# Reordered first loads and tile-by-tile rounding of normalized inputs in a two-layer encoder kernel

## What was changed

- The load queue takes the first two weight blocks around the constants: input, block 0, constants, block 1, layer parameters, bucket table, then block 2 onward.
- A matrix of ones for the first norm is set in the tile gs by GpSimd; TensorE does eight products with it ahead of the first sums of squares. The wait of TensorE for the constants comes behind these sums.
- Block 0 of layer 0 is split into high and low ahead of the first root, no longer between the scaled tiles.
- At all three places ScalarE makes the highs of the normalized tiles one tile at a time, and VectorE alternates two scaled tiles with the low of that pair.
- TensorE does the two products with the high of each tile as soon as that high is there, and the products with the two lows of a pair behind them. In the dense part this is a new function, first_up.

```diff
+WARM = 8
...
         @block.sync
         def _(sp):
             sp.dma_start(h[:, :, :], x).then_inc(s_x, 16)
+            load_block(sp, 0, wm[0, 0])
+            sp.dma_start(cst[:, :], cst_in).then_inc(s_cst, 16)
+            load_block(sp, 1, wm[0, 1])
+            sp.dma_start(pk[:, :], pk_in[0]).then_inc(s_pk, 16)
             sp.dma_start(onehot_sb, onehot).then_inc(s_relL, 16)
-            sp.dma_start(cst[:, :], cst_in).then_inc(s_cst, 16)
-            sp.dma_start(pk[:, :], pk_in[0]).then_inc(s_pk, 16)
             def load_ple(l, used):
                 for j in range(PLE_BLOCKS):
...
                     skip_block(sp, j, used(j))
             for l in range(DEPTH):
-                for j in range(MIX_BLOCKS):
+                for j in range(0 if l else 2, MIX_BLOCKS):
                     if j < RING:
                         used = ple_used(l - 1, j) if l and j < PLE_BLOCKS else None
                     else:
...
             def norm_sum(k, j):
                 pe.wait_ge(s_sq, k * KT + (j + 1))
-                m = pe.matmul(bank(7, 0, SEQ), con("ones"), mix[:, j, :], start=j == 0, stop=j == KT - 1,
-                              skip_group_check=True)
+                m = pe.matmul(bank(7, 0, SEQ), con("ones") if k else gs[:, 0, 0:P], mix[:, j, :], start=j == 0,
+                              stop=j == KT - 1, skip_group_check=True)
                 if j == KT - 1:
                     m.then_inc(s_ms, 1)
...
                     for k in range(KT):
                         if k % 4 == 0:
                             pe.wait_ge(s_ed, l * (2 * EARLY_BLOCKS) + (k // 4 + 1))
-                        if k % 2 == 0:
+                        pe.wait_ge(s_eih, l * KT + (k + 1))
+                        for half in range(2):
+                            hi, lo = weights(0, k, half * P, P)
+                            for w in (hi, lo):
+                                pe.matmul(bank(half, 0, SEQ), w, xhi[:, k, :], start=k == 0 and w is hi, stop=False,
+                                          skip_group_check=True)
+                        if k % 2:
                             pe.wait_ge(s_eil, l * 4 + (k // 2 + 1))
-                        for half in range(2):
-                            m = three(bank(half, 0, SEQ), weights(0, k, half * P, P), (xhi[:, k, :], xlo[:, k, :]),
-                                      k == 0, k == KT - 1)
-                            if k == KT - 1:
-                                m.then_inc(s_pj, 1)
+                            for q in (k - 1, k):
+                                for half in range(2):
+                                    m = pe.matmul(bank(half, 0, SEQ), weights(0, q, half * P, P)[0], xlo[:, q, :],
+                                                  start=False, stop=q == KT - 1, skip_group_check=True)
+                                    if q == KT - 1:
+                                        m.then_inc(s_pj, 1)
                 def product(dst, j, operands, first):
...
+                def first_up():
+                    for u in range(4):
+                        pe.wait_ge(s_wl, u + 1)
+                        for k in (2 * u, 2 * u + 1):
+                            pe.wait_ge(s_xh, k + 1)
+                            for t in range(4):
+                                col = (k % 2) * 512 + t * P
+                                pe.matmul(bank(t, 0, SEQ), whi[:, u, col:col + P], xhi[:, k, :], start=k == 0,
+                                          stop=False, skip_group_check=True)
+                                pe.matmul(bank(t, 0, SEQ), wlo[:, u, col:col + P], xhi[:, k, :], start=False,
+                                          stop=False, skip_group_check=True)
+                        pe.wait_ge(s_xl, u + 1)
+                        for k in (2 * u, 2 * u + 1):
+                            for t in range(4):
+                                col = (k % 2) * 512 + t * P
+                                m = pe.matmul(bank(t, 0, SEQ), whi[:, u, col:col + P], xlo[:, k, :], start=False,
+                                              stop=k == KT - 1, skip_group_check=True)
+                        m.then_inc(s_wu, 1)
                 def up(c, slot, units):
-                    if c is not None:
-                        pe.wait_ge(s_hm, c)
+                    pe.wait_ge(s_hm, c)
                     for u in range(4):
                         pe.wait_ge(s_wl, units + (u + 1))
                         for k in (2 * u, 2 * u + 1):
-                            if slot == 0 and c is None and k % 2 == 0:
-                                pe.wait_ge(s_xl, u + 1)
                             for t in range(4):
                                 col = (k % 2) * 512 + t * P
                                 m = three(bank(t, 0, SEQ), both(whi, wlo, slice(None), (slot + u) % SLOTS,
...
                                       first and half == 0 and m_ % 2 == 0, last and half == 1)
                         m.then_inc(s_wu, 1)
-                up(None, 0, 0)
+                first_up()
                 up(1, 4, 4)
                 down(0, 2, 8, 0, first=True)
                 with pe.Fori(0, (DENSE_CHUNKS - 3) // 2) as i:
...
             pe.sem_inc(s_wu, SLOTS)
             passes = pe.alloc_register("passes_pe")
-            pe.wait_ge(s_cst, 16)
+            pe.wait_ge(s_one, 1)
+            for j in range(WARM):
+                pe.matmul(bank(6, 0, SEQ), gs[:, 0, 0:P], gs[:, 0, :], start=True, stop=True)
             for j in range(KT):
                 norm_sum(0, j)
+            pe.wait_ge(s_cst, 16)
             for l in range(DEPTH):
                 project(l)
                 fnet(l)
...
                 def early_highs(j):
                     early_high(l, j)
-                def input_highs(first, last):
-                    for k in range(first, last):
-                        act.wait_ge(s_xn, l * (2 * KT) + (2 * k + 2))
-                        act.activation(xhi[:, 2 * k:2 * k + 2, :], xn[:, 2 * k:2 * k + 2, :],
-                                       ACT.Copy).then_inc(s_eih, 1)
-                if l == 0:
-                    early_highs(0)
-                    input_highs(0, 2)
+                def input_highs():
+                    for k in range(KT):
+                        act.wait_ge(s_xn, l * (2 * KT) + (k + 1))
+                        act.activation(xhi[:, k, :], xn[:, k, :], ACT.Copy).then_inc(s_eih, 1)
+                if l:
                     early_highs(1)
-                    input_highs(2, 4)
+                    input_highs()
                 else:
+                    input_highs()
                     early_highs(1)
-                    input_highs(0, 4)
                 early_highs(2)
                 act.wait_ge(s_pk, l * 16 + 16)
                 for pair in range(2):
...
                     high(units, first, u, r, j + (first % 2 + u) // 2)
             def dense():
-                for k in range(4):
-                    act.wait_ge(s_xn, KT + 2 * k + 2)
-                    act.activation(xhi[:, 2 * k:2 * k + 2, :], xn[:, 2 * k:2 * k + 2, :], ACT.Copy).then_inc(s_xh, 1)
+                for k in range(KT):
+                    act.wait_ge(s_xn, KT + k + 1)
+                    act.activation(xhi[:, k, :], xn[:, k, :], ACT.Copy).then_inc(s_xh, 1)
                 highs(2, 2, 6, MIX_ROUNDS, 1)
                 def chunk(c, par_, n, units, r, j, first=False):
...
             act.wait_ge(s_x, 16)
             for j in range(KT):
                 square(None, j)
+            early_high(0, 0)
             for l in range(DEPTH):
                 norm_root(l * 2)
                 project(l)
...
                 def input_low(k):
-                    dve.wait_ge(s_eih, l * 4 + (k + 1))
+                    dve.wait_ge(s_eih, l * KT + (2 * k + 2))
                     dve.tensor_tensor(xlo[:, 2 * k:2 * k + 2, :], xn[:, 2 * k:2 * k + 2, :],
                                       xhi[:, 2 * k:2 * k + 2, :], ALU.subtract).then_inc(s_eil, 1)
-                norm_scale(l * 2)
-                norm_out(l * 2, 0, 4)
                 if l == 0:
                     early_low(l, 0)
-                input_low(0)
-                norm_out(l * 2, 4, 6)
-                input_low(1)
-                norm_out(l * 2, 6, 8)
-                input_low(2)
-                input_low(3)
+                norm_scale(l * 2)
+                for k in range(4):
+                    norm_out(l * 2, 2 * k, 2 * k + 2)
+                    input_low(k)
                 for j in range(1, 5):
                     early_low(l, j)
                 dve.wait_ge(s_pk, l * 16 + 16)
...
             def dense():
                 def input_low(k):
-                    dve.wait_ge(s_xh, k + 1)
+                    dve.wait_ge(s_xh, 2 * k + 2)
                     dve.tensor_tensor(xlo[:, 2 * k:2 * k + 2, :], xn[:, 2 * k:2 * k + 2, :], xhi[:, 2 * k:2 * k + 2, :],
                                       ALU.subtract).then_inc(s_xl, 1)
-                norm_out(1, 0, 4)
```

(11 more changed lines are left out.)

## The computation

```python
for l in range(DEPTH):
    xn  = rmsnorm(h, norm_mix[l])            # sums of squares over 1024 features
    u   = xn @ w_in[l]                       # the projection for all mixers
    ...
    h   = h + mixed @ w_out[l]
    xn  = rmsnorm(h, norm_ffn[l])
    if l % 2 == 0:
        h = h + swiglu(xn, ffn_w1[l // 2], ffn_w3[l // 2], ffn_w2[l // 2])
    else:
        h = h + moe_swiglu(xn, moe_router[l // 2], moe_w1[l // 2], moe_w3[l // 2], moe_w2[l // 2])
    h = h + jax.nn.sigmoid(h @ ple_gate[l]) * (p[l] @ ple_proj[l])
out = rmsnorm(h, final_norm)
```

## Where the time went without the edit

| what | value |
|---|---|
| median of three runs | 2162.3 us |
| the profiled execution | 2162.01 us, span 2159.8 us |
| TensorE busy | 2103.2 us (97%) |
| VectorE busy | 1684.3 us (78%) |
| ScalarE busy | 1321.2 us (61%) |
| chain that ended last | PE 95%, DVE 2%, ACT 1%, DMA 1% |
| mean granted TensorE clock | 0.987 |

### Profiler output for the unedited kernel

How to read it: one execution, slowest core, us unless ns; L and a number is a source line. 1 busy time by engine, 2 the same in 40 slices (tenths; PEclk the granted TensorE clock), 3 DMA queues, 4 the chain that set the end, 5 groups by cost and what they waited for, 6 DMA issues and landing times.

```text
span 2159.8 us, 36991 instructions
## 1 busy us (share of the span) xinstructions
PE 2103.2 (97%) x13480; PEld 1885.4 (87%) x13480; DVE 1684.3 (78%) x2376; ACT 1321.2 (61%) x1852; POOL 23.9 (1%) x44
## 2 busy tenths in 40 slices
PE   6999999899998999999899999999999999999997
PEld 6999999899998999999878888888888888888886
DVE  3998866654556998766588888998888898888884
ACT  4545654544445455654477777777777777777773
POOL 0000100000000000100000000000000000000000
PEclk9999999999999999999899999999999999999998
DMA  6534436355354434443389899998989889899981
GB/s 248 175 134 147 141 148 234 137 195 190 120 197 164 174 117 161 156 179 134 138 315 365 333 347 338 356 359 333 362 334 349 342 342 372 324 355 337 342 311 69
DMA packets 74964, 533.17 MB, mean 247 GB/s; under 512 B 8655, under 2 KB 8655, under 8 KB 11000
## 3 DMA queue, kind: packets, MB, share of 16 engines
q1 hardware_dynamic: 72620, 525.04, 64.0%
q0 software_dynamic: 2048, 6.29, 1.6%
q10 hardware_dynamic: 204, 0.54, 0.1%
HBM read 530.74 MB, written 1.10 MB: 246 GB/s over the span
## 4 chain that ended last, share of the span: by engine, by line
PE 95%; DVE 2%; ACT 1%; DMA 1%; issue 0%; SPq 0%; DVEq 0%; ACTq 0%
PE ps L876 28%; PE ps L878 28%; PE ps L877 28%; PE ps L553 4%; PE ps L1041 1%; PE ps L1070 1%; PE ps L830 1%; PE ps L858 1%; PE ps L742 1%; PE ps L845 1%; PE ps L559 1%; DVE xn L1690 1%; DVE rstd L1684 0%; DMA ring<-w_ple 0%; DMA constants_sb<-constants 0%; DVE wlo L2080 0%
## 5 line engine op out<-in xcount | busy, mean ns | idle before, releaser
L2080 DVE TENSOR_TENSOR wlo<-ring,whi 128x1024 fp32r<-128x1024 f32 x746 | 873.1, 1221 | 144.1 <-ACT whi L1512 143.6
L1512 ACT ACTIVATE whi<-ring 128x1024 fp32r<-128x1024 f32 x746 | 749.5, 1055 | 142.2 <-PE ps L878 131.5
L876 PE MATMUL ps<-whi,xhi 128*128 128x512 f32 (+1 forms) x1160 | 439.3, 379 | 0.8 <-DVE xlo L2206 0.8
L878 PE MATMUL ps<-whi,xlo 128*128 128x512 f32 (+1 forms) x1160 | 429.4, 370 | 0.0
L877 PE MATMUL ps<-wlo,xhi 128*128 128x512 f32 x904 | 356.9, 395 | 0.0
L876 PE MATMUL ps<-xhi,whi 128*128 128x256 f32 x1024 | 293.5, 287 | 19.3 <-DVE xlo L1712 12.8
L877 PE MATMUL ps<-xlo,whi 128*128 128x256 f32 x1024 | 288.9, 282 | 0.0
L878 PE MATMUL ps<-xhi,ring_lo 128*128 128x256 f32 x928 | 262.0, 282 | 0.0
L878 PEld LDWEIGHTS ps<-whi,xlo 128*128 128x128 f32 x1160 | 219.0, 189 | 40.4
L876 PEld LDWEIGHTS ps<-whi,xhi 128*128 128x128 f32 x1160 | 219.4, 189 | 35.5 <-DVE xlo L2206 1.2
L876 PEld LDWEIGHTS ps<-xhi,whi 128*128 128x128 f32 x1024 | 196.2, 192 | 22.2 <-issue 12.3
(11 more groups left out here) (281 smaller groups left out, 3703.4 us busy)
## 6 DMA issues: line engine op xcount, KB each, us to landing
ring<-w_experts SPq DMA_DIRECT2D x340, 1024.0 KB, 5.2
ring<-w_mixers SPq DMA_DIRECT2D x114, 1024.0 KB, 4.9
ring<-w_dense SPq DMA_DIRECT2D x33, 1024.0 KB, 4.8
ring<-w_ple SPq DMA_DIRECT2D x10, 1024.0 KB, 4.8
bias<-bias_rows POOLq DMA_DIRECT2D x8, 256.0 KB, 6.5
cvfa<-bias_rows POOLq DMA_DIRECT2D x8, 256.0 KB, 5.2
constants_sb<-constants SPq DMA_DIRECT2D x1, 1048.0 KB, 8.0
h<-x_in SPq DMA_DIRECT2D x1, 1024.0 KB, 5.6
```

Of the source, the lines that this page charges most:

```text
L876: pe.matmul(dst, lhs[0], rhs[0], start=first, stop=False, skip_group_check=True)
L878: return pe.matmul(dst, lhs[1], rhs[0], start=False, stop=last, skip_group_check=True)
L1512: act.activation(whi[:, slot, :], ring[:, j % RING, lo:lo + UNIT], ACT.Copy).then_inc(s_wh, 1)
L2080: dve.tensor_tensor(wlo[:, slot, :], ring[:, j % RING, lo:lo + UNIT], whi[:, slot, :], ALU.subtract).then_inc(s_wl, 1)
```

## A guess before measuring

TensorE (97% busy) was taken to bound the kernel, so only its waits at the three norms could give time. Layer 0 -3.6, dense -1.0 and layer 1 +0.1 made -4.5 us: 2157.8 us, range 2155.0 to 2161.0.

## Timing with the edit

The edit hardly moved the run time (-0.28%).

The kernel takes 2156.5 us (median of 8 runs, 2154.84 to 2157.81) against 2162.5 us for the kernel before in the same comparison. The ratio is 0.9972, 95% interval [0.9963, 0.9981]: 6.0 us or 0.28% faster, somewhere between 4 and 8 us. The profiled execution took 2154.84 us with a span of 2152.8 us. TensorE is busy for 98% of it, and the mean granted clock is 0.988.

What follows compares the result with a forecast made beforehand.

Steps and rivals of the forecast that it cites:

- Two of the forecast's steps: Layer 0 start: block 1 starts near 26.4 us, 3.6 us saved; layer 1: block 1's first low at 665.6, 0.1 lost.
- this path: Start of layer 0: VectorE starts near 11.4 us, first high product near 17.4, block 1 near 26.4; 3.6 us saved.
- two of its terms: Layer 0 start: constants land some 1.8 us later, near 11.4; a pair takes 2.07 us on VectorE, 8.3 for four.
- The dense part: Dense norm: first product 0.95 us after the first scaled tile instead of 2.4; about 1 us saved.
- The forecast stall for the low of weight unit 2: Dense part: lows of weight units 2 and 3 come later, so products stall shortly near 434 us.
- Layer 1: Norm of layer 1: inputs end at 664.4 us, block 1's first low at 665.6, against 665.4 before; 0.1 us lost.
- the step that failed: Pair time on VectorE: 0.84 for two tiles, about 0.5 wait for the second high, 0.72 low; 2.07 us.
- The feared slower outcome: First blocks of dense and layer 1: half clock costs 5 and 2 us, about 2167 us; slower 0.08.

Runs made afterwards that it cites:

- The new start alone: New order of loads, ones set on the chip with eight early products, split ahead of the root, against the kernel before: 2157.33 us, ratio 0.9981.
- The highs first alone: Highs tile by tile and products on highs first at all three norms, loads, ones and split as before, against the kernel before: 2159.87 us, ratio 0.9990.

## Looking back

### Why the prediction was right, and where it was off

The kernel went from 2162.5 to 2156.5 us, ratio 0.9972 [0.9963, 0.9981]; forecast were 2157.8 us with a range of 2155 to 2161. That is 6.0 us gained (4 to 8) where 4.5 were forecast. Two of the forecast's steps came out larger in the profiles, by 1.3 us at the start and by 0.5 in layer 1; the interval is too wide to tell their sum of 1.8 from the 1.5 measured.

**The main cause** is the start of layer 0. Before, the first sums of squares waited for the ones in the constants (from 9.67 us), and VectorE, which makes the scaled tiles and the lows and, with ScalarE, the root, had its first instruction at 15.20 us. With the ones set on the chip the sums end at about 10.9 us, and VectorE starts at 10.76, when the constants land; the second weight block then starts at 25.22 us and not at 30.15. The new start alone, with highs and lows in pairs as before, took 2157.33 us, by the ratio 4.1 us faster than the kernel before [1.9 to 6.3], which took 2161.77 us in that comparison. Its parts need each other: with the old order of loads the whole change took 2159.91 us, as ScalarE then got the first weight block at 13.1 us instead of 8.1; with the ones from the constants, and no early products, it took 2159.61 us, as VectorE then waited 3.8 us for the sums. Whether the old order of loads would do with the first block split behind the root, as before, was not tried.

**The forecast named this path** (constants, lows of block 0, root, tiles, lows of block 1) and gave it 3.6 us. The path was right and two of its terms were too long: it measured 4.9. The constants landed at 10.76 and not at 11.4, so moving a 1 MB block ahead of them and a 0.2 MB table behind them cost 1.1 us (9.67 to 10.76) and not 1.8. That is 0.64 of the 1.3 us. A pair of tiles takes 1.96 us on VectorE and not 2.07, mostly as the low holds it for 0.61 us (17.08 to 17.69) and not 0.72, which makes 0.4 over four pairs. From the landing to the first scaled tile it was 4.96 us and not 5.1, and block 1 had started at 30.15 before the change and not at 30.0, 0.15 each. The Trainium skill, "DMA: Bandwidth & Descriptors", section on queues, rings and completion order, says that each DMA engine consumes a queue's descriptors in ring order. The traces agree: in the whole change with the old order of loads the constants land at about 9.5 us and block 0 behind them at 13.1; with block 0 ahead of them it is at ScalarE by 8.1 and they land at 10.7.

**The dense part was forecast to gain 1.0 us and did.** There are eight profiles: of the kernel before, of the kernel after and of the six runs with a part of the change alone or without a part. From the reciprocal of the dense norm to TensorE's first product behind the first gate it is 18.6 us in the six with the products on highs first (18.55 to 18.62), and 19.65 and 19.83 in the two without. The forecast stall for the low of weight unit 2 is there, 0.99 us. The first product comes 1.34 us closer to the first scaled tile (1.08 us behind it instead of 2.42), and after the stall and the slower pairs 1.0 of it is left.

**Layer 1 was forecast to lose 0.1 us, and here the forecast missed.** From the reciprocal of its norm (654.26 us before, 646.90 after) to the first product of the second weight block it is 10.94 us and not 11.34, so 0.4 us is gained. That product, before and after:

```profile
665.60 0.28 PE L876 MATMUL ps<-xhi,whi 128*128 128x256 f32 x1
```

```profile
657.84 0.39 PE L887 MATMUL ps<-xhi,whi 128*128 128x256 f32 x1
```

The forecast had this block wait for its first low from VectorE until 11.34 us after the reciprocal. In two of the other profiles with this order (the one with the old order of loads and the one without early products) TensorE does wait for that low, 0.40 us, but until 10.93: the step that failed is again the time of a pair, 0.11 us too long four times. The six profiles with this order lie between 10.93 and 11.28 us, the two without at 11.29 and 11.34. Where it is more than 10.94, TensorE itself comes last, as it starts 1.3 us earlier and then runs at half clock for longer (5.5 and 6.0 us, against 3.1 before).

**The highs first alone** took 2159.87 us, by the ratio 2.2 us faster than the 2161.77 us of the kernel before [0 to 4.1]. With the 4.1 of the start this makes 6.3, against 6.0 for both, so the two halves add up within their intervals.

**Two parts of the change give no time by themselves.** Without the eight early products the kernel took 2156.27 us and the first product came at 16.75 us instead of 16.80: the sums were slower (5.14 us against 3.62), but VectorE took the variance at 13.0 in both, behind the lows of block 0. With those lows moved back behind the first two scaled tiles it took 2155.4 us, and the second block started 0.4 us earlier: VectorE works through the same list from 10.7 us on, in either order.

**The feared slower outcome did not come.** The forecast's strongest way to a slower kernel was that broken-up products keep the clock at half through the first blocks of the dense part and of layer 1, at 0.213 us a product instead of 0.117. In layer 1 a part of it came: from its first product on, TensorE ran at half clock for 5.1 us against 3.1 before, and the second block still started earlier. In the dense part it was 3.4 us against 5.7. At the start of layer 0, windows over TensorE in the profile of the kernel after, with busy time, instructions, granted clock and DMA:

```profile
15.00:17.00 2.00, 0.20 (x1) 0.50 1.00 389
17.00:19.00 2.00, 2.00 (x10) 0.50 0.99 410
19.00:20.00 1.00, 1.00 (x7) 0.50 1.07 442
20.00:22.00 2.00, 2.00 (x19) 0.99 1.01 418
22.00:24.00 2.00, 2.00 (x17) 1.00 1.00 418
24.00:26.00 2.00, 1.25 (x10) 1.00 0.48 156
```

The clock is at half (1.2 GHz) where TensorE had idled ahead of the first product and rises to full (2.4 GHz) near 20.0 us, 3.2 us after it, against 4.2 before the change (22.58 to 26.77). At half clock the twelve products of a pair of tiles need some 2.6 us (12 times 0.213, an estimate), longer than the 1.96 us in which a pair comes, so they run without gaps; the only idle time that the profile shows from there to block 1 is 0.75 us, for the first low of that block. The Trainium skill, "TensorE: Matmul & The Clock Gate", Part 1 on the clock gate, says that the clock has these two levels and that one kernel shows a different number of slow products from run to run. The windows agree on the two levels (0.50 and 1.00); with one profile of each kernel, the second is not shown. Among the eight kernels the half-clock stretch around the start of the dense part is 6.8 us long in three and 3.4 in the others; the two with the old order of products are among the three, so the change may have a part in it.

What stays open is the split of the last microsecond. The profiled executions differ by 7.1 us, of which 4.9 lie ahead of block 1 of layer 0 and 0.9 in the dense part and the rest of that layer. The remainder is a half-clock stretch that the profile of before has in the mixers of layer 0 (1.5 us) and that of after in those of layer 1 (1.0 the other way, with the 0.4 us gained at that layer's norm in it), and 0.7 us in the experts, where the change does nothing and the eight profiles scatter from 1093.2 to 1097.9 us.

### What to carry to other kernels

At the head of a kernel, follow the engine that makes the first operands rather than the first matmul: list what it has to do, find what its first instruction waits for, and move that load, or set the constant on the chip. Removing that idle time was worth about twice as much as letting the matmuls start on the first half of their operands (4.1 us against 2.2, with intervals that overlap), because the start of the next block still hung on the same engine. Breaking work into smaller pieces to start earlier costs the producer a hand-over for each pair (0.48 us here), and little of it is kept where the next stage waits for that producer: first products 1.3 us earlier became 1.0 us in the dense part, 0.6 at the start of layer 0 (25.2 us against 25.8 with the new start alone) and 0.4 in layer 1.

### What the runs showed of the hardware that was not expected

The granted clock falls to half also while TensorE is busy throughout, around the end of a group of small products. In the profile of before it did so in the mixers of layer 0, in that of after in the mixers of layer 1 (windows over TensorE, before first):

```profile
50.60:54.00 3.40, 3.40 (x19) 0.50 0.30 92
```

```profile
706.10:709.50 3.40, 3.40 (x18) 0.50 0.37 152
```

The mixers of layer 0 from block 1 on took 391.3 and 391.4 us in the profiles with no such stretch, 392.7 to 393.1 in those with one, and 394.2 in the one with two, whatever the kernel. So each costs about 1.5 us, which is a quarter of what this change is worth, and a single profile can't tell such an effect from one of the change. Ahead of the stretch of before stand six products with weights of 33x8; ahead of that of after stand 32 products of 128x16, the last of them already at half clock (the first line is of before, the second of after, with 31 of the 32):

```profile
47.09 2.74 PE L644 MATMUL ps<-ybr 33*8 33x512 f32 x6
```

```profile
702.96 3.74 PE L557 MATMUL ps<-params_sb,xn 128*128 128x16 f32 x31
```

All eight profiles have three such groups: the six products and 32 of the others in layer 0, and another 32 in layer 1. Around 12 of these 24 groups the clock falls, from 1.2 us ahead of the group's end to 1.0 us behind it, and behind the first weight block the mixers have no half-clock stretch anywhere else. The change doesn't touch these products. What decides at which of them the clock falls is not shown, and no run left them out. In layer 1 the stretch stands in five of the six profiles with the products on highs first and in neither of the two without, and costs 1.3 to 1.9 us there (400.8 to 401.4 us with one, against 399.5 in the sixth). With one profile of each kernel it stays open whether the change brings it on or chance does; if it is the change, it gives back about what the dense part and layer 1 win.
